# Delta rule preparation: q, k and v turned to tokens raw, norms summed along the free axis per tile, q and k turned back

## The chip, the cores and the metric

The kernel runs on 1 core of one Trainium2 chip. The metric is the device time of one execution in microseconds (us); the kernel before has a median of 6252.59 us over 3 runs (6251.66 to 6260.26). TensorE is written PE (PEld for its weight loads), VectorE DVE, ScalarE ACT, GpSimd POOL, SyncE SP.

## The reference, cut to what matters

One inference step of a backbone with two layers, 128 context tokens and 512 latent tokens (640 in all). In each layer, after one combined input projection, three mixers run; the change lies in the gated DeltaNet. Its q and k are divided by their norms before the scan:

```python
def _l2n(x):
    return x * lax.rsqrt(jnp.sum(x * x, -1, keepdims=True) + NORM_EPS)

def _gdn_branch(gqkv, ga, gb, gz, conv_w, A_log, dt_bias, norm_g, S0):
    ...
    qkv = jax.nn.silu(_dwconv(gqkv, conv_w)).astype(F32)
    q, k, v = [a.reshape(B, T, G_HEADS, G_DH) for a in jnp.split(qkv, 3, -1)]
    q = _l2n(q) * (G_DH ** -0.5)
    k = _l2n(k)
    ...
    o_f, S_f = _gdn_scan(q, k, v, g[:, :, 0], beta[:, :, 0], S0[:, 0])
```

There are 4 heads of 128 channels; everything is in 32-bit floats.

## The kernel before

The program is a sequence of stages per layer (a loop of two turns at the end of the program): modulation, mLSTM, DeltaNet with attention, merge, and the experts (PEER), which gather rows of two large tables by indirect DMA. A stage is made of blocks. In a block each engine has its own instruction list, written out by hand, with semaphore waits between engines; at the end of a block all engines meet, so that the last instruction of a block on any engine holds up the next block. No scheduler moves anything.

`stage_deltanet` has three blocks. In the first, the projection writes q, k and v with channels on the partitions and tokens along the free axis: `g_qkv` holds 12 chunks of 128 channels (0 to 3 the heads of q, 4 to 7 of k, 8 to 11 of v) by 646 tokens, and convolution and SiLU follow (the last SiLU is L1346). The third block is the scan (from L1440): five passes over tiles of 128 tokens in both directions, with a chain of PE, ACT, POOL and DVE work. It needs q and k normed with channels on the partitions (`qT`, `kT` in `g_qkv`), and k normed and v raw with tokens on the partitions (`g_k`, `g_v`, copied tile by tile).

The second block (L1354 to L1424), between the two, is the one that changes. I call it the norm block. Before, it works in five steps:

- POOL sets constants (L1364 to L1370); PE waits for them.
- For each of the 8 chunks of q and k, ACT squares 640 tokens (L1377) into one of two buffers, and PE sums the 128 channels with a weight of 8 columns of which one is ones (L1404 for 128 tokens, L1405 for 512), so that row c of the result holds the square sums of chunk c.
- ACT takes the roots of the 8 x 640 sums (L1380, L1381) after loading the table that has the root; DVE takes the reciprocals (L1390, 8 partitions). Meanwhile PE turns v to tokens and ACT copies it (L1423, L1384).
- For each chunk PE spreads row c of the 8 x 640 reciprocals over 128 partitions by a product with a one-row selector (L1414, L1415), and DVE multiplies the chunk in `g_qkv` by the spread row (L1393, L1394). Two pairs of banks take turns.
- After the last multiplication PE turns k to tokens, 4 transposes of 128 x 128 for each of 5 tiles, and DVE copies each tile (L1423, L1397), over two banks.

```python
for c in range(8):
    dve.wait_ge(g_rb, c + 1)
    V.tensor_tensor(qkv[:, c, 0:P], qkv[:, c, 0:P], pb[2 + 2 * (c % 2)][:, 0:P], ALU.mult)
    V.tensor_tensor(qkv[:, c, P:TOK], qkv[:, c, P:TOK], pb[3 + 2 * (c % 2)][:, :], ALU.mult).then_inc(g_nr, 1)
```

`chain(...)` and its `link(...)` make an engine wait for its own instruction. A stage ends with POOL clearing each semaphore of the stage (L141).

Of the kernel before, what the change touches and what calls it, by code (L numbers as in the profile page):

```python
# [18 lines left out]
P = 128  # L19
# [3 lines left out]
NT = 5  # L23
TOK = NT * P
NH = 4
DH = 128
EPS = 1e-6
# [72 lines left out]
def program(nc, A, outs, scratch):  # L100
# [4 lines left out]
    ALU = mybir.AluOpType  # L105
    ACT = mybir.ActivationFunctionType
    AX = mybir.AxisListType
    mm = nc.tensor.matmul
    tr = nc.tensor.transpose
    ds = bass.ds  # L110
    V, S, G = nc.vector, nc.scalar, nc.gpsimd
# [6 lines left out]
    with top:  # L118
        def sb(scope, name, shape, dt=f32):
            return scope.enter_context(nc.sbuf_tensor(name, shape, dt))  # L120

        def sem(name):

            s = stage_scope[-1].enter_context(nc.semaphore(name))
            stage_sems.append(s)
            return s
# [1153 lines left out]
        TCONV = TOK + 2  # L1280

        def stage_deltanet(l, O):
            (g_cw, g_cwt, g_cwe, g_pad, g_eps, g_cv, g_si, g_sq, g_ss, g_sr, g_ri, g_rb, g_nr, g_ktr, g_kte, g_vte,
             g_bai, g_sp, g_Ar, g_Tv0, g_Tvu) = [sem("g_" + n) for n in (
                "conv_w_in", "conv_w_transposed", "conv_w_evac", "pads_zeroed", "eps_set", "conv", "silu", "squared", "square_sum", "root",
                "inverse_norm", "inverse_norm_spread", "normed", "kv_transposed", "k_evac", "v_evac", "beta_decay", "spread_set", "A_read", "Tv_begun", "Tv_updated")]
            (g_st_in, g_zero, g_D, g_KK, g_dm, g_E, g_QE, g_ket, g_A, g_at, g_atc, g_T, g_atm, g_X, g_Xc, g_Y, g_kb, g_W, g_Wc, g_vn, g_vnc,
             g_in, g_inc, g_it, g_O, g_up, g_S, g_out) = [sem("g_" + n) for n in (
                "state_in", "zeroed", "D", "KK_QK", "masked", "E", "E_products", "KE_transposed", "A", "A_transposed", "At_copied", "T",
# [2 lines left out]
            with ExitStack() as st:  # L1292
# [59 lines left out]
                kt = sb(tokens, "g_k", [P, NT, 512])  # L1352
                vt = sb(tokens, "g_v", [P, NT, 512])
                with ExitStack() as cst:  # L1354
                    sq = sb(cst, "g_sq", [P, 2, TOK])
                    root = sb(cst, "g_root", [8, TOK])
                    coef = sb(cst, "g_coef", [8, 2])
                    pick = sb(cst, "g_pick", [P, 15])
                    spread = sb(cst, "g_spread", [8, 8, P])
                    with nc.Block() as block:  # L1360
                        @block.gpsimd
                        def _(pool):
                            link = chain("pool", pool)
                            link(G.memset(coef[:, 0:1], 1.0))  # L1364
                            link(G.memset(coef[:, 1:2], EPS))
                            link(G.memset(pick[:, :], 0.0))

                            G.memset(coef[0:4, 0:1], float(DH)).then_inc(g_eps, 1)
                            G.memset(coef[0:4, 1:2], DH * EPS).then_inc(g_eps, 1)
                            G.memset(pick[:, 7:8], 1.0).then_inc(g_eps, 1)  # L1370

                        @block.scalar
                        def _(act):
                            for c in range(8):
                                if c >= 2:
                                    act.wait_ge(g_ss, c - 1)
                                S.activation(sq[:, c % 2, :], qkv[:, c, 0:TOK], ACT.Square).then_inc(g_sq, 1)  # L1377
                            act.wait_ge(g_eps, 3)
                            act.wait_ge(g_ss, 8)
                            S.activation(root[:, 0:P], pb[0][0:8, 0:P], ACT.Sqrt, scale=coef[:, 0:1], bias=coef[:, 1:2])  # L1380
                            S.activation(root[:, P:TOK], pb[1][0:8, :], ACT.Sqrt, scale=coef[:, 0:1], bias=coef[:, 1:2]).then_inc(g_sr, 1)  # L1381
                            for i in range(NT):
                                act.wait_ge(g_ktr, i + 1)
                                S.activation(vt[:, i, :], pb[6 + i % 2][:, :], ACT.Copy).then_inc(g_vte, 1)  # L1384

                        @block.vector
                        def _(dve):
                            V.tensor_copy(spread[:, :, :], ident[0:8, 0:8, None].to_broadcast([8, 8, P])).then_inc(g_sp, 1)
                            dve.wait_ge(g_sr, 1)
                            V.reciprocal(root[:, :], root[:, :]).then_inc(g_ri, 1)  # L1390
                            for c in range(8):
                                dve.wait_ge(g_rb, c + 1)
                                V.tensor_tensor(qkv[:, c, 0:P], qkv[:, c, 0:P], pb[2 + 2 * (c % 2)][:, 0:P], ALU.mult)  # L1393
                                V.tensor_tensor(qkv[:, c, P:TOK], qkv[:, c, P:TOK], pb[3 + 2 * (c % 2)][:, :], ALU.mult).then_inc(g_nr, 1)  # L1394
                            for i in range(NT):
                                dve.wait_ge(g_ktr, NT + i + 1)
                                V.tensor_copy(kt[:, i, :], pb[6 + (NT + i) % 2][:, :]).then_inc(g_kte, 1)  # L1397

                        @block.tensor
                        def _(pe):  # L1400
                            pe.wait_ge(g_eps, 3)
                            for c in range(8):
                                pe.wait_ge(g_sq, c + 1)
                                mm(pb[0][0:8, 0:P], pick[:, 7 - c:15 - c], sq[:, c % 2, 0:P], start=(c == 0), stop=(c == 7))  # L1404
                                mm(pb[1][0:8, :], pick[:, 7 - c:15 - c], sq[:, c % 2, P:TOK], start=(c == 0), stop=(c == 7)).then_inc(g_ss, 1)  # L1405
                            for i in range(2 * NT):
                                t, o = i % NT, (8, 4)[i // NT]
                                if i == NT:
                                    pe.wait_ge(g_sp, 1)
                                    pe.wait_ge(g_ri, 1)  # L1410
                                    for c in range(8):
                                        if c >= 2:
                                            pe.wait_ge(g_nr, c - 1)
                                        mm(pb[2 + 2 * (c % 2)][:, 0:P], spread[:, c, :], root[:, 0:P], start=True, stop=True)  # L1414
                                        mm(pb[3 + 2 * (c % 2)][:, :], spread[:, c, :], root[:, P:TOK],  # L1415
                                           start=True, stop=True).then_inc(g_rb, 1)
                                    pe.wait_ge(g_nr, 8)
                                if i >= NT + 2:
                                    pe.wait_ge(g_kte, i - NT - 1)
                                elif i >= 2:  # L1420
                                    pe.wait_ge(g_vte, i - 1)
                                for h in range(4):
                                    last = tr(pb[6 + i % 2][:, h * P:(h + 1) * P], qkv[:, o + h, t * P:(t + 1) * P], ident)  # L1423
                                last.then_inc(g_ktr, 1)  # L1424

                qT = lambda h, c: qkv[:, h, c * P:(c + 1) * P]
                kT = lambda h, c: qkv[:, 4 + h, c * P:(c + 1) * P]
# [780 lines left out]
```

## Time and profile before

| | us |
|---|---|
| median of 3 runs | 6252.59 |
| span of the profiled execution, first to last instruction | 6243.0 |
| norm block, layer 0 (452.07 to 494.67) | 42.60 |
| norm block, layer 1 (3562.09 to 3601.62) | 39.53 |
| scan without its end, layer 0 (494.95 to 806.50) | 311.55 |
| scan without its end, layer 1 (3601.90 to 3916.60) | 314.70 |

The profile gives the profiled execution by its span alone; the median of the runs is 9.6 us above it. The norm block is read from the first ACT instruction after the projection block (L1377) to the end of the last DVE copy (L1397); the next block's first instruction stands 0.28 us later. The two blocks together are 82.1 us, 1.3% of the span. The granted clock of PE is given as a share of full speed; its two levels are 1.2 GHz (0.50) and 2.4 GHz (1.00).

### The profile page before, as it was taken

Reading aid. Unit: us, or ns where it says so; the run is one execution under the profiler, and the core shown is the slowest. Engines: PE = TensorE matmul, PEld = TensorE weight load, DVE = VectorE, ACT = ScalarE, POOL = GpSimd, SP = SyncE. Lnnn points to the kernel's source line nnn. Section 1 sums busy time; section 2 is a strip of 40 time slices with the busy share of each in tenths; the row PEclk is TensorE's granted clock in tenths of the full one; section 3 lists DMA queues with packets and bytes.
Section 4 is the critical chain, followed back from the end, with each engine's and each line's share of the span. In section 5 each row is a group of like instructions: output and inputs, shape, how many; then the busy total and the mean of one; then the engine's idle time right before and its main releaser. Section 6 shows DMA issues by size and latency. Waiting matters only on the chain. (4 is left out here: it accounts for less than half of the span.)

```text
span 6243.0 us, 68933 instructions
## 1 busy us (share of the span) xinstructions
PE 5143.2 (82%) x24692; PEld 3507.9 (56%) x24692; DVE 3382.4 (54%) x7407; ACT 1401.0 (22%) x3148; POOL 3267.9 (52%) x3110
## 2 busy tenths in 40 slices
PE   6978878986888888887769789789868888888787
PEld 5767878983444444443257678789734444444332
DVE  3355643137666666666333655421376666666663
ACT  2231233111222222222122312331112122222221
POOL 2123420227777777777621234202277777777775
PEclk8888988998999999999978889889989999999999
DMA  4310011239999999999933100122399999999998
GB/s 143 122 43 8 1 42 59 68 129 343 408 405 404 398 406 406 397 389 382 350 133 116 43 8 1 42 65 78 126 347 409 403 406 397 399 406 400 370 409 345
DMA packets 507311, 1530.52 MB, mean 245 GB/s; under 512 B 57411, under 2 KB 155667, under 8 KB 504661
## 3 DMA queue, kind: packets, MB, share of 16 engines
q0 software_dynamic: 369536, 1342.48, 55.0%
q1 hardware_dynamic: 134772, 181.44, 8.7%
q8 instruction: 202, 3.31, 0.2%
q10 hardware_dynamic: 2656, 2.11, 0.1%
q14 instruction: 145, 1.18, 0.1%
HBM read 1520.75 MB, written 5.09 MB: 244 GB/s over the span
## 5 line engine op out<-in xcount | busy, mean ns | idle before, releaser
L2152 PE MATMUL pb<-vb,x_diags 128*128 128x512 f32 x5120 | 2497.9, 612 | 645.0 <-DMA vb<-in_p_v,x_idx 632.2
L1949 DVE CUSTOM_DVE_ANT_0 ub<-ub,h 128x1024 f32<-128x1024 f32 x1280 | 1567.6, 1225 | 1086.7 <-DMA ub<-in_p_u,x_idx 1075.5
L2152 PEld LDWEIGHTS pb<-vb,x_diags 128*128 128x128 f32 x5120 | 874.0, 189 | 1546.4 <-issue 1309.7
L1888 POOL DMA_INDIRECT ub<-in_p_u,x_idx x1280 | 1314.0, 1027 | 486.4 <-issue 363.1
L1888 POOL DMA_INDIRECT vb<-in_p_v,x_idx x1280 | 1280.8, 1001 | 412.0 <-issue 279.8
L2118 PEld LDWEIGHTS pb<-h2T,Wq 128*128 128x128 f32 x2560 | 458.9, 192 | 502.8 <-issue 500.6
L2072 ACT ACTIVATE x_diags<-identity,x_coefs 128x128 f32<-128x128 f32 x1280 | 416.1, 392 | 545.3 <-PE pb L2152 490.0
L2118 PE MATMUL pb<-h2T,Wq 128*128 128x128 f32 x2560 | 470.4, 275 | 1.5 <-DMA Wq<-in_p_wq 0.9
L244 PE MATMUL pb<-e_Whi,hS_hi 128*128 128x256 f32 x1280 | 382.0, 298 | 38.3 <-DVE e_Wlo L1770 38.3
L245 PE MATMUL pb<-e_Wlo,hS_hi 128*128 128x256 f32 x1280 | 360.3, 281 | 0.0
L246 PE MATMUL pb<-e_Whi,hS_lo 128*128 128x256 f32 x1280 | 359.6, 281 | 0.0
L2035 ACT ACTIVATE x_qT<-pb 128x256 f32<-128x256 f32 x80 | 30.7, 384 | 1344.7 <-PE pb L2118 1344.7
L1779 DVE TENSOR_TENSOR e_sg<-e_sg,pb 128x256 f32<-128x256 f32 x120 | 50.6, 421 | 443.0 <-PE pb L1720 443.0
L1475 POOL TENSOR_TENSOR g_AM<-g_AtW,con 128x512 f32<-128x512 f32 x120 | 178.0, 1501 | 184.6 <-PE pb L1528 135.8
L244 PEld LDWEIGHTS pb<-e_Whi,hS_hi 128*128 128x128 f32 x1280 | 242.9, 190 | 42.1 <-DVE e_Wlo L1770 39.1
L245 PEld LDWEIGHTS pb<-e_Wlo,hS_hi 128*128 128x128 f32 x1280 | 242.9, 190 | 3.0
L246 PEld LDWEIGHTS pb<-e_Whi,hS_lo 128*128 128x128 f32 x1280 | 241.7, 189 | 0.0
L1808 POOL TENSOR_TENSOR mg<-mg,e_sg 128x256 f32<-128x256 f32 x80 | 87.8, 1098 | 272.9 <-DVE e_sg L1779 272.9
L1805 POOL COPY mg<-e_sg 128x256 f32<-128x256 f32 x40 | 32.8, 820 | 361.6 <-DVE e_sg L1779 361.6
L1538 PE MATMUL pb<-g_Tt,g_EX 128*128 128x128 f32 x960 | 177.0, 278 | 0.0
L1528 PE MATMUL pb<-g_Tv,g_AM 128*128 128x128 f32 x960 | 145.1, 303 | 33.9 <-POOL g_AM L1475 33.9
L2041 ACT ACTIVATE x_sc<-pb 128x256 f32<-128x256 f32 x80 | 30.7, 384 | 614.4 <-PE pb L2129 611.1
(401 smaller groups left out, 8081.9 us busy)
## 6 DMA issues: line engine op xcount, KB each, us to landing
adaW<-in_ada_w SPq DMA_DIRECT2D x40, 1024.0 KB, 10.7
e_Wg<-in_w_in SPq DMA_DIRECT2D x24, 1024.0 KB, 6.1
ub<-in_p_u,x_idx POOLq DMA_INDIRECT x1280, 6.6
vb<-in_p_v,x_idx POOLq DMA_INDIRECT x1280, 6.6
m_W<-in_w_in SPq DMA_DIRECT2D x16, 1024.0 KB, 5.6
Wq<-in_p_wq SPq DMA_DIRECT2D x8, 2048.0 KB, 16.9
g_W<-in_w_in SPq DMA_DIRECT2D x10, 1024.0 KB, 5.4
yT<-in_ada_w SPq DMA_DIRECT2D x8, 1024.0 KB, 5.4
```

Of the source, the lines that this page charges most:

```text
L244: mm(out, lhs(0, k), rhs(0, k), start=(k == 0), stop=False)
L245: mm(out, lhs(0, k), rhs(1, k), start=False, stop=False)
L246: last = mm(out, lhs(1, k), rhs(0, k), start=False, stop=(k == n_k - 1))
L1475: G.tensor_tensor(v4(AM[d][:, :]), v4(AtW[d][:, :]), lvlT(d, j), ALU.mult).then_inc(g_atm, 1)
L1528: last = mm(B[1][:, sl(h)], AM[d][:, sl(h)], Tv[d][:, sl(h)], start=True, stop=True)
L1538: last = mm(B[3][:, sl(h)], EX[d][:, sl(h)], Tt[d][:, sl(h)], start=True, stop=True)
L1808: G.tensor_tensor(dst, dst, sg[:, i % 4, :], ALU.add).then_inc(e_ad, 1)
L1888: G.indirect_dma_start(ring[:, n % RING, :], None, table, bass.IndirectOffsetOnAxis(ap=idx[:, i % LIVE, s:s + 1], axis=0)).then_inc(in_[n ...
L1949: V.tensor_tensor_reduce(out=ub[:, n % RING, :], in0=ub[:, n % RING, :], in1=h2[:, t, :], scale=1.0, scalar=0.0, op0=ALU.mult, op1=ALU.add ...
L2072: S.activation(diag[:, n % DRING, :], ident[:, :], ACT.Copy, scale=coef[:, i % LIVE, s:s + 1]).then_inc(x_diag, 1)
L2118: last = mm(pb[4 + i % 2][:, c * P:(c + 1) * P], Wq[:, k, (2 * h + c) * P:(2 * h + c + 1) * P], hT[:, k, t * P:(t + 1) * P], start=(k == 0 ...
L2152: last = mm(pb[2 * (t % 2) + j][:, :], diag[:, n % DRING, :], vb[:, n % RING, 512 * j:512 * j + 512], start=(h == 0 and s == 0), stop=(h = ...
```

## The change

The norm block is written anew; nothing else is. For each tile of 128 tokens, PE turns the raw q, k and v to tokens, each a group of 4 transposes into one bank (k, q, v in this order; banks 0 and 1 for k, 2 and 3 for q, 4 and 5 for v). With tokens on the partitions the sum over a head's 128 channels runs along the free axis: ACT squares the bank, DVE reduces to 4 numbers per token, adds the epsilon, ACT takes the root, DVE the reciprocal, and DVE multiplies k and q out of the banks, k straight into `g_k`. PE then turns the normed k and q back (banks 6 and 7), and DVE (k) and ACT (q) copy them to `g_qkv`. ACT copies v. POOL has no work in the block. The stage has 2 semaphores more to clear.

```diff
-                        @block.gpsimd
...
+                        @block.tensor
+                        def _(pe):
+                            def to_tokens(t):
+                                for first, bank, done, freed in ((4, raw_k[t % 2], g_ktr, g_kn), (0, raw_q[t % 2], g_qtr, g_qn), (8, raw_v[t % 2], g_vtr, g_vte)):
+                                    if t >= 2:
+                                        pe.wait_ge(freed, t - 1)
+                                    for h in range(4):
+                                        last = tr(bank[:, h * P:(h + 1) * P], qkv[:, first + h, t * P:(t + 1) * P], ident)
+                                    last.then_inc(done, 1)
+
+                            def to_channels(t):
+                                for src, bank, ready, done, freed in ((kt[:, t, :], pb[6], g_kn, g_kbk, g_kch), (qn[:, t % 2, :], pb[7], g_qn, g_qbk, g_qch)):
+                                    pe.wait_ge(ready, t + 1)
+                                    if t:
+                                        pe.wait_ge(freed, t)
+                                    for h in range(4):
+                                        last = tr(bank[:, h * P:(h + 1) * P], src[:, h * P:(h + 1) * P], ident)
+                                    last.then_inc(done, 1)
+
+                            to_tokens(0)
+                            to_tokens(1)
+                            for t in range(NT):
+                                to_channels(t)
+                                if t + 2 < NT:
+                                    to_tokens(t + 2)
...
                         @block.scalar
                         def _(act):
...
+                            for i in range(NT + 2):
+                                if i < NT:
+                                    for j, (bank, done) in enumerate(((raw_k[i % 2], g_ktr), (raw_q[i % 2], g_qtr))):
+                                        act.wait_ge(done, i + 1)
+                                        if i >= 2:
+                                            act.wait_ge(g_ss, 2 * (i - 2) + j + 1)
+                                        S.activation(sq[:, i % 2, j, :], bank[:, :], ACT.Square).then_inc(g_sq, 1)
+                                if 1 <= i <= NT:
+                                    t = i - 1
+                                    act.wait_ge(g_ms, t + 1)
+                                    S.activation(ms[:, t, :, :], ms[:, t, :, :], ACT.Sqrt).then_inc(g_sr, 1)
+                                    act.wait_ge(g_vtr, t + 1)
+                                    S.activation(vt[:, t, :], raw_v[t % 2][:, :], ACT.Copy).then_inc(g_vte, 1)
+                                if i >= 2:
+                                    t = i - 2
+                                    act.wait_ge(g_qbk, t + 1)
+                                    S.activation(tiles_of(0, t), v4(pb[7][:, :]), ACT.Copy).then_inc(g_qch, 1)
 
                         @block.vector
                         def _(dve):
...
+                            link = chain("dve", dve)
+                            for i in range(NT + 2):
+                                if i < NT:
+                                    for j in range(2):
+                                        dve.wait_ge(g_sq, 2 * i + j + 1)
+                                        V.tensor_reduce(ms[:, i, j, :], sq[:, i % 2, j, :].rearrange("p (h e) -> p h e", h=4), AX.X, ALU.add).then_inc(g_ss, 1)
+                                    dve.wait_ge(g_ss, 2 * i + 2)
+                                    link(V.tensor_scalar(ms[:, i, 0, :], ms[:, i, 0, :], EPS, None, ALU.add))
+                                    V.tensor_scalar(ms[:, i, 1, :], ms[:, i, 1, :], float(DH), DH * EPS, ALU.mult, ALU.add).then_inc(g_ms, 1)
+                                if 1 <= i <= NT:
+                                    t = i - 1
+                                    dve.wait_ge(g_sr, t + 1)
+                                    link(V.reciprocal(ms[:, t, :, :], ms[:, t, :, :]))
+                                    for j, (out, bank, done) in enumerate(((kt[:, t, :], raw_k[t % 2], g_kn), (qn[:, t % 2, :], raw_q[t % 2], g_qn))):
+                                        if j and t >= 2:
+                                            dve.wait_ge(g_qbk, t - 1)
+                                        V.tensor_tensor(v4(out), v4(bank[:, :]), ms[:, t, j, :, None].to_broadcast([P, 4, DH]), ALU.mult).then_inc(done, 1)
+                                if i >= 2:
+                                    t = i - 2
+                                    dve.wait_ge(g_kbk, t + 1)
+                                    V.tensor_copy(tiles_of(4, t), v4(pb[6][:, :])).then_inc(g_kch, 1)
```

How the instructions stand on three engines. On PE, the norm block before, around the point where the square sums end and the spreading begins (`g_pick` is the weight with one column of ones, `g_spread` the one-row selectors):

```order
L1404 MATMUL pb<-g_sq,g_pick 8x128
L1405 MATMUL pb<-g_sq,g_pick 8x512
L1423 MATMUL pb<-identity,g_qkv 128x128 x20
L1414 MATMUL pb<-g_root,g_spread 128x128
L1415 MATMUL pb<-g_root,g_spread 128x512
```

and the block now, its first two tiles and one turn (`g_k` and `g_qn` are the normed k and q with tokens on the partitions):

```order
L1368 MATMUL pb<-identity,g_qkv 128x128 x24
L1377 MATMUL pb<-identity,g_k 128x128 x4
L1377 MATMUL pb<-identity,g_qn 128x128 x4
L1368 MATMUL pb<-identity,g_qkv 128x128 x12
L1377 MATMUL pb<-identity,g_k 128x128 x4
```

The 32 products of the block are gone; the 40 transposes have become 100, and the 12 that bring the next tile stand behind the 8 that turn the last one back.

On ACT, the same block before (-) and its first turns now (+):

```order
-L1377 ACTIVATE g_sq<-g_qkv 128x640 x8
-L1380 ACT_TABLE_LOAD
-L1380 ACTIVATE g_root<-pb,g_coef 8x128
-L1381 ACTIVATE g_root<-pb,g_coef 8x512
-L1384 ACTIVATE g_v<-pb 128x512 x5
+L1387 UNCONDITIONAL_BRANCH
+L1395 ACTIVATE g_sq<-pb 128x512 x4
+L1399 ACT_TABLE_LOAD
+L1399 ACTIVATE g_ms<-g_ms 128x8
+L1401 ACTIVATE g_v<-pb 128x512
+L1395 ACTIVATE g_sq<-pb 128x512 x2
+L1399 ACTIVATE g_ms<-g_ms 128x8
```

The one table load of the block stays one, ahead of the first root; squares and copies after it need none.

On DVE, one turn of the block now (the third; `g_ms` holds the sums, roots and reciprocals):

```order
L1414 TENSOR_REDUCE g_ms<-g_sq 128x4 x2
L1416 TENSOR_SCALAR g_ms<-g_ms 128x4
L1417 TENSOR_SCALAR g_ms<-g_ms 128x4
L1421 RECIPROCAL g_ms<-g_ms 128x8
L1425 TENSOR_TENSOR g_k<-pb,g_ms 128x512
L1425 TENSOR_TENSOR g_qn<-pb,g_ms 128x512
L1429 COPY g_qkv<-pb 128x4x128
```

Before, DVE had one reciprocal over 8 partitions, 16 multiplications and 5 copies in the block. The reduction of a tile now stands ahead of the multiplication of the tile before it, and the copy of the tile before that one stands last.

## Rows read from the trace of the kernel before

**Rows 1.** The page, its first line.
```profile
span 6243.0 us, 68933 instructions
```

**Rows 2.** Stretches: us; busy (count) of PE, PEld, DVE, ACT, POOL; clock; DMA share, GB/s.
```profile
452.07:494.67 42.60, 36.59 (x104) 18.26 (x104) 15.36 (x23) 10.93 (x16) 0.96 (x6) 0.62 0.00 0
3562.09:3601.62 39.53, 33.73 (x104) 16.93 (x104) 15.37 (x23) 10.93 (x16) 0.96 (x6) 0.69 0.00 0
```

**Rows 3.** Timeline of layer 0: start, us, engine, instruction, [idle before <- what ended it].
```profile
452.07 1.36 ACT L1377 ACTIVATE g_sq<-g_qkv 128x640 f32<-128x640 f32 x2 [0.29 <-PEq L569]
...
463.76 0.86 PEld L1423 LDWEIGHTS pb<-identity,g_qkv 128*128 128x128 f32 x8 [0.86 <-issue]
...
466.36 4.14 DVE L1390 RECIPROCAL g_root<-g_root 8x640 f32<-8x640 f32 x1 [13.59 <-ACT g_root L1381]
...
488.29 0.68 DVE L1394 TENSOR_TENSOR g_qkv<-g_qkv,pb 128x512 f32<-128x512 f32 x1
...
489.02 4.91 PE L1423 MATMUL pb<-identity,g_qkv 128*128 128x128 f32 x20 [0.98 <-DVE g_qkv L1394]
490.18 0.69 DVE L1397 COPY g_k<-pb 128x512 f32<-128x512 f32 x1 [1.21 <-PE pb L1423]
...
493.98 0.69 DVE L1397 COPY g_k<-pb 128x512 f32<-128x512 f32 x1 [0.35 <-PE pb L1423]
```

**Rows 4.** Groups on ACT by form: shapes, count, busy us, mean ns, idle before.
```profile
L1384 ACT ACTIVATE g_v<-pb 128x512 f32<-128x512 f32 x10 | 5.7, 587 | 2.4 <-PE pb L1423 2.4
...
L926 ACT ACTIVATE fin_sq<-m_O 128x512 f32<-128x512 f32 x10 | 5.4, 616 | 26.4 <-PEq L718 26.4
...
L2054 ACT ACT_TABLE_LOAD x2 | 2.6, 1283 | 0.0
...
L2054 ACT ACTIVATE nrm_ss<-nrm_ss 128x4 f32<-128x4 f32 x2 | 0.4, 208 | 1.2 <-DVE nrm_ss L1975 1.2
...
L2054 ACT ACTIVATE nrm_ss<-nrm_ss 128x1 f32<-128x1 f32 x2 | 0.4, 202 | 0.0
```

**Rows 5.** Groups on DVE by form, and five reductions in the timeline.
```profile
L1397 DVE COPY g_k<-pb 128x512 f32<-128x512 f32 x10 | 6.9, 692 | 4.3 <-PE pb L1423 4.3
...
L1255 DVE TENSOR_TENSOR a_O<-pb,a_mx 128x512 f32<-128x512 f32 x10 | 6.9, 691 | 51.8 <-PE pb L1186 51.7
...
L1253 DVE RECIPROCAL a_mx<-a_mx 128x8 f32<-128x8 f32 x10 | 2.0, 203 | 0.3
...
L304 DVE TENSOR_SCALAR norm_stats<-norm_stats 128x5 f32<-128x5 f32 x2 | 0.3, 172 | 33.1 <-ACT nrm_junk L296 33.1
...
327.86 3.06 DVE L938 TENSOR_REDUCE fin_ms<-fin_sq 128x4 f32<-128x512 f32 x5 [1.35 <-ACT fin_sq L926]
```

**Rows 6.** Transposes and the granted clock: the timeline of PE, then stretches.
```profile
1370.19 3.68 PE L2099 MATMUL pb<-identity,vb 128*128 128x128 f32 x16 [13.02 <-DMA vb<-in_p_keys]
...
446.17:451.00 4.83, 0.00 (x0) 0.00 (x0) 4.11 (x5) 1.91 (x6) 0.00 (x0) 0.91 0.00 0
...
1370.20:1375.00 4.80, 4.80 (x23) 4.80 (x24) 2.77 (x4) 0.25 (x1) 0.00 (x0) 0.50 1.05 388
...
1375.00:1376.00 1.00, 0.41 (x3) 0.17 (x1) 0.00 (x0) 0.90 (x2) 0.00 (x0) 0.94 1.04 403
...
71.84:77.50 5.66, 3.94 (x16) 3.14 (x16) 4.99 (x7) 1.79 (x3) 0.00 (x0) 0.50 0.00 0
```

**Rows 7.** The scan without its end, and its first stretch at 0.50, in both layers.
```profile
494.95:806.50 311.55, 279.57 (x2180) 263.23 (x2180) 172.22 (x290) 66.81 (x131) 125.35 (x94) 0.93 0.02 4
...
3601.90:3916.60 314.70, 283.25 (x2180) 266.18 (x2180) 171.95 (x290) 66.79 (x131) 125.29 (x94) 0.91 0.02 4
...
498.00:504.00 6.00, 5.83 (x20) 4.56 (x21) 0.69 (x1) 0.63 (x1) 5.92 (x8) 0.50 0.01 4
...
3605.00:3621.00 16.00, 15.76 (x56) 12.60 (x56) 3.44 (x6) 1.26 (x2) 6.41 (x8) 0.50 0.00 1
```

**Rows 8.** Semaphores that POOL clears between stages: ns min/median/max.
```profile
L141 POOLq EVENT_SEMAPHORE_RANGE_CLEAR  x546: 37/44/48, 11.9 to 6242.7; - x182
```

More of the change, by code:

```diff
@@ L1282, in stage_deltanet @@
         def stage_deltanet(l, O):
[L1283 to L1286, printed above, removed]
+            (g_cw, g_cwt, g_cwe, g_pad, g_cv, g_si, g_sq, g_ss, g_ms, g_sr, g_kn, g_qn, g_ktr, g_qtr, g_vtr, g_vte, g_kbk, g_qbk, g_kch, g_qch,
+             g_bai, g_Ar, g_Tv0, g_Tvu) = [sem("g_" + n) for n in (
+                "conv_w_in", "conv_w_transposed", "conv_w_evac", "pads_zeroed", "conv", "silu", "squared", "square_sum", "mean_square", "root", "k_normed", "q_normed",
+                "k_tokens", "q_tokens", "v_tokens", "v_evac", "k_channels", "q_channels", "k_evac", "q_evac", "beta_decay", "A_read", "Tv_begun", "Tv_updated")]
             (g_st_in, g_zero, g_D, g_KK, g_dm, g_E, g_QE, g_ket, g_A, g_at, g_atc, g_T, g_atm, g_X, g_Xc, g_Y, g_kb, g_W, g_Wc, g_vn, g_vnc,
@@ L1354, in stage_deltanet @@
                 with ExitStack() as cst:
[L1355 to L1359, printed above, removed]
-                    with nc.Block() as block:
-                        @block.gpsimd
[L1362 to L1370, printed above, removed]
+                    sq = sb(cst, "g_sq", [P, 2, 2, 512])
@@ new lines, in stage_deltanet @@
+                    qn = sb(cst, "g_qn", [P, 2, 512])
+                    ms = sb(cst, "g_ms", [P, NT, 2, 4])
+                    tiles_of = lambda first, t: qkv[:, first:first + 4, t * P:(t + 1) * P]
+                    raw_k, raw_q, raw_v = pb[0:2], pb[2:4], pb[4:6]
+                    with nc.Block() as block:
+                        @block.tensor
[21 more added lines that the diff above has]
+                                    to_tokens(t + 2)
@@ L1372, in _ @@
                         @block.scalar
                         def _(act):
[L1374 to L1384, printed above, removed]
+                            for i in range(NT + 2):
[15 more added lines that the diff above has]
+                                    S.activation(tiles_of(0, t), v4(pb[7][:, :]), ACT.Copy).then_inc(g_qch, 1)
@@ L1386, in _ @@
                         @block.vector
                         def _(dve):
[L1388 to L1424, printed above, removed]
```

## The prediction

> **What bounds the kernel now.** I read first where the norm block begins and ends, since all engines meet at both ends and nothing outside it is edited. It takes 42.60 us in layer 0 and 39.53 us in layer 1 [rows 2], 82.1 of the span's 6243.0 us [rows 1]. So whatever the block loses the program loses, and the most that can be had is 82 us. No transfer runs in it (DMA share 0.00 [rows 2]) and no engine is full: PE 36.6 us of 42.6, DVE 15.4, ACT 10.9. PE looks like the bound, but its granted clock is 0.62 and 0.69 of full speed, and the timeline shows a chain through all engines. The reader should see four pieces in it [rows 3]: until 463.76 square sums over 8 chunks; until 466.36 the table load and the roots; 4.14 us of reciprocal on 8 partitions, while PE and ACT only move v; then, until 488.97 (488.29 + 0.68), spreading and multiplying; last, until 494.67, k to tokens. 11.7 + 2.6 + 4.1 + 18.5 + 5.7 = 42.6. Everything behind it waits for its end. In layer 1 the clock was 1.00 longer, hence 3.1 us less.
>
> **What is removed.** All of that: per layer 32 products (16 with 8 columns, 16 with 8 rows), the wide reciprocal, 8 squares of 640, 16 multiplications, and POOL's six constants. The constants need no term of their own: they lay at the block's front. The question is only how long the new chain is.
>
> **Prices of the new chain.** A group is 4 transposes. 8 transposes at clock 1.00 take 0.86 us [rows 3], so a group takes 0.43, and 0.85 at 0.50, as 16 in 3.68 show [rows 6]. From the start of a cold group to the start of its reader is 1.16 us (489.02 to 490.18); from the end of a DVE instruction to PE's start 0.05 (488.97 to 489.02) [rows 3]. The warm hand-off I estimate as 1.16 - 0.43 = 0.73. No row has a square that reads a bank; the nearest are a square from SBUF, 0.616, and a copy out of a bank, 0.587 [rows 4]: I take 0.60, and either end moves a turn by under 0.02. A root of 128 x 4 is 0.21, a table load 1.28 [rows 4]. On DVE five reductions of one tile take 3.06, so one follows another after 0.61 and the last takes 0.68; a multiplication by a broadcast out of a bank 0.69, a copy 0.69, the reciprocal of 128 x 8 0.20, a small scalar operation 0.17 [rows 5]. A wait of DVE for itself adds 0.04 (estimate, from the same five hand-offs). So from the end of a tile's second reduction: 0.04 + 0.20 + 0.09 for the two scalar operations, 0.24 for the reciprocal, then k, q and the copy at 0.61, 0.61, 0.69: 2.48 us.
>
> **The loop.** The program's order makes the turns nearly serial. PE turns tile t back only when DVE has ended its copy of tile t-1, the last thing in a DVE turn; only behind that does PE fetch tile t+2; and DVE opens its next turn with the reduction of that tile. So one turn at 0.50, from one copy's end to the next: 0.05; three groups (k back, q back, k to tokens) 2.56; the q group to its square 1.16; square 0.60; hand-off 0.03; reduction 0.68; then 2.48. Together 7.56 us, with PE at work for 5 groups, 4.27 us, and DVE idle for about 3.5. The root and two copies on ACT and the v group on PE lie beside it, under DVE's 2.48 and under the next groups; if that cover went, ACT's 4 x 0.60 + 0.21 would still be shorter than the turn.
>
> **The sum, cold.** PE starts with six groups. The square of tile 1's q starts at 4 x 0.85 + 1.16 = 4.57 and ends at 5.17; table load to 6.46, root to 6.67, reciprocal to 6.95, k multiplied at 7.64. Four groups later and through square, reduction and 2.48, the first turn ends at 15.2 (7.64 + 0.05 + 2.56 + 1.16 + 0.60 + 0.03 + 0.68 + 2.48). Two more turns: 30.3. The end has no tile to fetch: reciprocal and two multiplications to 31.8, copy of tile 3 to 32.4, the last k group and its copy to 34.3, the last q group and ACT's copy to 35.1. So 35.1 us against 42.6 and 39.5.
>
> **The sum, warm.** With groups of 0.43 the two reductions queue behind the k square: 0.05 + 0.86 + 0.73 + 0.60 + 0.03 + 0.61 + 0.68 + 2.48 = 6.04 us a turn. The first turn, whose q waits for its multiplication, ends at 13.9, two more at 25.9, the block, by the same end with shorter groups, at 29.9.
>
> Which it is hangs on the clock. The rows speak both ways: transposes alone, without idle time from 1370.19, brought it from 0.50 to 1.00 at about 1375.1; with PE idle from 446.17 it fell before 451 (mean 0.91); and bursts of 8 transposes with 1.7 us between them stayed at 0.50 [rows 6]. Here bursts of 4.3 us alternate with 3.3 us of idle PE: the six first groups may raise the clock, the waits will lower it again. I put the block a quarter of the way from cold to warm, 33.8 us. Layer 0 gains 42.6 - 33.8 = 8.8, layer 1 39.5 - 33.8 = 5.7. Two semaphores more are cleared in each layer at 0.044 us [rows 8], 0.2 in all. Gain 14.3 us: a span of 6228.7 against 6243.0, and since the median stands 9.6 above the span, 6238.3 us. What follows in the program is unchanged, but for the clock that the scan starts at: its first stretch lay at 0.50 for 6 us and more in layer 0 and for 16 in layer 1, and the scan took 311.55 and 314.70 [rows 7]. Shifting its start redraws that by about 3 us each way, which no row lets me place.
>
> **A rule against it.** The Trainium skill (TensorE: Matmul & The Clock Gate, Part 4: PE-mode transpose) says that the full clock does not engage for transposes, which do not count as PE work in the same way. By it the block is the cold one throughout and the gain 11.7 us. The row of 1370.20 to 1376.00 disagrees [rows 6]: transposes alone preceded the rise.
>
> **The rivals.** First, cold throughout, as a mechanism of this kernel: every burst ends before the clock rises. Gain 7.5 + 4.4 - 0.2 = 11.7, time 6240.9. For it: the bursts that stayed at 0.50; against it: the rise at 1375. Second, warm throughout: 12.7 + 9.6 - 0.2 = 22.1, time 6230.5; against it stand 3.9 us of idle PE per turn of 6.0. Third, hand-offs that cost more here than in the rows, since each turn has some eight hand-offs and waits: at 0.2 us more for each, three turns, the fill and the end lose some 6 us a layer, the cold block is about 41 us, and nothing is gained: 6252. Against it: the hand-offs between DVE and PE are measured in this very block. A second table load per tile, for squares after a root, would belong here; the program has one load per block, and in the experts' norm four roots with squares between them have two loads in two layers [rows 4]. Fourth, on the other side: the scan's start. If PE comes to it cold and its first passes stay at 0.50, the block's gain is lost there. Layer 1 had 9 us more at 0.50 and 3.15 us more time [rows 7], 0.34 us for each. To be slower by 0.2% it must lose 14.3 + 12.5 = 27 us, 40 more cold us in each layer; with the whole first pass cold in both (62 us a pass, less 6.5 and 16) it is 102 x 0.34 = 35 us, 6273. Against it: the clock rose within 16 us both times.
>
> **How the numbers follow.** 0.2% is 12.5 us, about what a measurement here can tell from no change. Forecast 0.50, cold 0.22, warm 0.13, costly hand-offs 0.12, scan 0.03. With 3 us either way from the scan's clock, the forecast's 14.3 passes 12.5 in about 7 of 10 cases (0.35), the cold case in 4 of 10 (0.09), warm always: 0.57 faster. The rest of these two and the third rival are 0.40 no change; slower 0.03. The range reaches from just below the warm case, 6229, to cold with 6 us of scan clock and some dearer hand-offs, 6248; it leaves out the third and fourth rivals and about a third of the warm one.
>
> **What would show it.** Right: the block from its first to its last instruction 30 to 35 us in both layers; one table load; a turn of DVE (copy to copy) between 6.0 and 7.6 us, with DVE idle ahead of the first reduction, put down to ACT's square; a group of transposes mostly 0.85 us, not 0.43. Wrong: a block of 40 us, turns over 8 us, a gap somewhere else in the turn, or a scan whose length moved by more than the block's.

## The result and the profile after

Changed kernel 6216.2 us (10 runs, 6209.5 to 6236.2), kernel before 6256.4 us in the same comparison (10 runs, 6241.9 to 6291.3): a ratio of 0.9936 with a 95% interval of 0.9918 to 0.9954, so 40 us faster (29 to 51). The forecast was 14.3 us. The profiled executions span 6243.0 [rows 1] and 6213.4 us.

The stretches of the norm block after, in the columns of [rows 2], each from PE's first transpose to the end of ACT's last copy:

```profile
447.72:482.39 34.67, 21.55 (x100) 19.59 (x100) 18.64 (x40) 13.05 (x26) 0.00 (x0) 0.60 0.00 0
3554.30:3589.00 34.70, 20.31 (x100) 18.52 (x100) 18.53 (x40) 12.97 (x27) 0.06 (x1) 0.65 0.00 0
```

34.7 us in both layers, against 42.60 and 39.53 [rows 2]. One turn on DVE, in the timeline of layer 0, and the copy that ends the next:

```profile
461.79 0.68 DVE L1429 COPY g_qkv<-pb 128x512 f32<-128x512 f32 x1
466.08 0.69 DVE L1414 TENSOR_REDUCE g_ms<-g_sq 128x4 f32<-128x512 f32 x1 [3.61 <-ACT g_sq L1395]
466.93 0.69 DVE L1414 TENSOR_REDUCE g_ms<-g_sq 128x4 f32<-128x512 f32 x1 [0.17 <-ACT g_sq L1395]
467.65 0.17 DVE L1416 TENSOR_SCALAR g_ms<-g_ms 128x4 f32<-128x4 f32 x1
467.86 0.17 DVE L1417 TENSOR_SCALAR g_ms<-g_ms 128x4 f32<-128x4 f32 x1
467.94 0.20 DVE L1421 RECIPROCAL g_ms<-g_ms 128x8 f32<-128x8 f32 x1
468.17 0.69 DVE L1425 TENSOR_TENSOR g_k<-pb,g_ms 128x512 f32<-128x512 f32 x1
468.77 0.68 DVE L1425 TENSOR_TENSOR g_qn<-pb,g_ms 128x512 f32<-128x512 f32 x1
469.37 0.68 DVE L1429 COPY g_qkv<-pb 128x512 f32<-128x512 f32 x1
```

Copy to copy it is 469.37 - 461.79 = 7.58 us, with 3.61 us of idle DVE ended by ACT's square. PE in the same turn, and ACT's table load (the only one of layer 0's block):

```profile
462.62 1.08 PE L1377 MATMUL pb<-identity,g_k 128*128 128x128 f32 x4 [3.50 <-DVE g_qkv L1429]
463.50 1.06 PE L1377 MATMUL pb<-identity,g_qn 128*128 128x128 f32 x4
464.35 2.76 PE L1368 MATMUL pb<-identity,g_qkv 128*128 128x128 f32 x12
470.20 1.09 PE L1377 MATMUL pb<-identity,g_k 128*128 128x128 f32 x4 [3.08 <-DVE g_qkv L1429]
```
```profile
452.63 1.28 ACT L1399 ACT_TABLE_LOAD   x1
```

Group follows group by 0.85 to 0.88 us, the price at a granted clock of 0.50. PE waits for DVE's copy; only then does it turn the last tile back and fetch the next.

So the block does what was forecast, and 4.8 + 7.9 = 12.7 us of the 40 are found in it. The two profiled spans differ by 29.6 us, and most of what the blocks leave of that lies where nothing was edited: the block of layer 0 begins 4.4 us earlier (447.7 against 452.1), the experts of layer 0 take about 4 us longer and those of layer 1 about 12 less. That is the question for the runs.

### The profile page after: what moved, and what is told of

The parts are those of the page before. It is cut to its first block and busy times, and to the rows that moved or that the text cites. A ratio compares the mean times of both kernels' runs of the same rounds, so it can differ in the third digit from the quotient of the medians.

```text
span 6213.4 us, 68983 instructions
## 1 busy us (share of the span) xinstructions
PE 5100.3 (82%) x24684; PEld 3501.9 (56%) x24684; DVE 3388.3 (55%) x7441; ACT 1403.9 (23%) x3168; POOL 3259.5 (52%) x3098
## 5 line engine op out<-in xcount | busy, mean ns | idle before, releaser
L1813 POOL TENSOR_TENSOR mg<-mg,e_sg 128x256 f32<-128x256 f32 x80 | 87.7, 1097 | 273.1 <-DVE e_sg L1784 273.1
```

What stands on the lines that cost most here:

```text
L1813: G.tensor_tensor(dst, dst, sg[:, i % 4, :], ALU.add).then_inc(e_ad, 1)
```

## Experiments

For each program I took from its trace, per layer, the block between the start of the last SiLU and the scan's first instruction (about 1 us more than the stretches above), and scan and attention behind it, up to the merge's first instruction on ACT. *Sum* adds the four; *beyond* is the measured difference (ratio less 1, times 6253 us) less what the sum lost against 1129, its mean over the four profiles of the unedited instructions (before, e1, e11, e17). Each ratio is against the kernel before in the same comparison.

The expectations name their theories by letters: A, what lies beyond the blocks is scatter between executions; B, B1 and B2, it belongs to the change (B1 to when the next stage starts, B2 to the program's code); C, each program's code has an offset of its own; D, the place of tables in memory; P, GpSimd's instructions as such; E and F, it lies in the experts, or in the stages that remain without them.

| | median us | ratio (95%) | blocks | scan and attention | sum | beyond |
|---|---|---|---|---|---|---|
| before | 6252.6 | | 43.8, 40.7 | 519.4, 524.2 | 1128 | |
| changed | 6216.2 | 0.9936 (0.9918 to 0.9954) | 35.9, 35.5 | 520.1, 521.3 | 1113 | -24 |
| e1 before | 6251.9 | 1.0001 (0.9982 to 1.0021) | 44.4, 40.6 | 520.5, 524.6 | 1130 | 0 |
| e2 changed | 6225.7 | 0.9958 (0.9940 to 0.9975) | 35.9, 35.4 | 521.2, 520.8 | 1113 | -11 |
| e3 padded | 6248.7 | 0.9988 (0.9972 to 1.0003) | 42.6, 42.1 | 519.9, 521.6 | 1126 | -5 |
| e4 ahead | 6218.4 | 0.9935 (0.9911 to 0.9959) | 27.0, 26.9 | 525.7, 524.0 | 1104 | -15 |
| e5 changed | 6227.7 | 0.9962 (0.9944 to 0.9979) | 35.4, 35.8 | 518.9, 522.6 | 1113 | -8 |
| e6 before, no GpSimd | 6236.3 | 0.9973 (0.9952 to 0.9993) | 40.4, 40.2 | 522.0, 525.2 | 1128 | -16 |
| e7 changed, GpSimd | 6223.0 | 0.9951 (0.9932 to 0.9971) | 35.9, 35.6 | 519.9, 521.4 | 1113 | -14 |
| e8 ahead | 6217.6 | 0.9941 (0.9919 to 0.9963) | 26.6, 25.7 | 520.6, 524.3 | 1097 | -5 |
| e9 before, GpSimd + 6 | 6243.4 | 0.9986 (0.9968 to 1.0004) | 44.3, 40.6 | 519.8, 523.6 | 1128 | -8 |
| e10 before, VectorE + 6 | 6240.2 | 0.9984 (0.9966 to 1.0002) | 40.4, 44.2 | 525.0, 520.0 | 1130 | -11 |
| e11 before, memory | 6250.3 | 0.9997 (0.9979 to 1.0015) | 40.5, 44.4 | 523.1, 520.0 | 1128 | -1 |
| e12 changed, VectorE + 6 | 6237.2 | 0.9987 (0.9963 to 1.0011) | 35.4, 35.8 | 520.7, 521.4 | 1113 | +8 |
| e13 changed | 6229.4 | 0.9975 (0.9959 to 0.9991) | 35.5, 35.6 | 521.0, 521.2 | 1113 | 0 |
| e14 as e12 | 6250.9 | 0.9993 (0.9977 to 1.0009) | 35.7, 35.4 | 520.5, 521.2 | 1113 | +12 |
| e15 as e6 | 6242.8 | 0.9991 (0.9976 to 1.0006) | 40.1, 43.5 | 526.4, 521.0 | 1131 | -8 |
| e16 as e10 | 6242.0 | 0.9980 (0.9965 to 0.9996) | 44.4, 40.5 | 520.3, 524.7 | 1130 | -13 |

Two things are plain in the table. The sum of blocks, scan and attention is the same in every profile of a program within 3 us (6 for e4 and e8), though one block of the kernel before can be 4 us longer than the other. And each single "beyond" carries the ratio's interval, some 11 us either way.

**e1 and e2: both kernels again, without an edit.**

> The kernel before, unchanged, against itself. The changed kernel gained some 40 us where its two norm blocks got only 12.5 us shorter by the two profiles (42.6 and 39.5 to 34.8 each), and the rest lies in stages that were not edited: 4.4 us ahead of the first block, 12.4 in the experts of layer 1, 3 in the scan of layer 1, against 4.4 lost in the experts of layer 0. Theory A (spread): these stages vary that much from execution to execution of one program; then a second profile of this kernel has its experts' stretches more than 5 us away from 1754 and 1742 us, and the ratio is 1.000 with an interval of 0.002 or more either way. Theory B (systematic): the kernel before always has these lengths; then its second profile repeats 1754 and 1742 within 3 us and the start of the first norm block at 452 within 1 us, and the ratio is 1.000 with a narrow interval.

> The changed kernel, unchanged. Theory A (spread): with new runs of both the gain is what the blocks give, 12.5 us, a ratio of 0.998, and the lengths of the other stages have moved again. Theory B (systematic): 0.9936 again, 40 us, with the first norm block starting near 447.6 us and the experts of layer 1 near 1729 us.

e1: 1.0001, but 12 executions between 6237 and 6276 us. From the experts' first instruction to their last normalization (L1955 before) its profile has 1700.6 and 1719.1 us, that of before 1708.8 and 1709.8: in layer 1 they differ by over 9 us with not one instruction changed. e2: 25 us median difference, not 40; its experts took 1711.9 and 1722.2 us in an execution of 6250.2 us. Theory A holds for the scatter; on the size of the gain e2 stands between the two.

**e3: the block padded to its old length.** In the ACT list of the changed kernel:

```diff
+                            act.wait_ge(g_qch, NT)
+                            act.wait_ge(g_ss, 2 * NT)
+                            for r in range(6):
+                                S.activation(sq[:, 1, :, :], sq[:, 0, :, :], ACT.Copy).then_inc(g_sq, 1)
+                                act.wait_ge(g_sq, 2 * NT + r + 1)
```

> The changed kernel with six copies of 1024 columns by ScalarE at the end of the norm block, each waiting for the last, estimated at 1.05 + 0.04 us each: 6.5 us a layer, 13.1 in all, so that the block is as long as before while its code is the new one. Theory A (spread, block additive): the time of the kernel before, a ratio of 1.000, and 13 us over the changed kernel of the same call. Theory B1 (what follows depends on when it starts): all of the 40 us come back, a ratio of 1.000, 40 over the changed kernel. Theory B2 (what follows depends on the program's code or semaphores, not on the block's length): 13 us over the changed kernel and 27 us under the kernel before, 0.9957.

```profile
484.54 6.49 ACT L1409 ACTIVATE g_sq<-g_sq 128x1024 f32<-128x1024 f32 x6
```

The pad is this row of 6.49 us; the blocks are 42.6 and 42.1 us. At 0.9988 the time goes back with the block, as A (1.000) has it; B1 (1.000) isn't excluded, B2 (0.9957) is. Over the changed kernel of the same comparison (e2) it is 23 us by the medians, where A had 13 and B1 40.

**e4 and e8: the next tile fetched ahead.**

```diff
                             for t in range(NT):
-                                to_channels(t)
                                 if t + 2 < NT:
                                     to_tokens(t + 2)
+                                to_channels(t)
```

> The changed kernel with one order swapped on TensorE: the 12 transposes that bring tile t+2 stand ahead of the 8 that turn tile t back, instead of behind them. It undoes the serial turn that the prediction described. If the turn is that chain (7.58 us measured), it becomes, from the end of the k multiplication: 0.05 + 0.85 (k group) + 1.16 (q group to its square) + 0.60 + 0.03 + 0.68 (reduction) + 0.04 + 0.20 + 0.09 + 0.24 + 0.61 = 4.55 us, with TensorE at work for 4.27 of them at a granted clock of 0.50; the first turn and two more lose some 3 us each, the block is 26 to 27 us, and the program 16 us shorter than the changed kernel. If TensorE, now nearly without idle time, gets to 1.00, a turn is set by VectorE's 4.2 us and the block is 24 to 26. Rival: the turn is set by hand-offs and not by this order; then the block stays at 33 to 35 us and the time is the changed kernel's.

> The version with the next tile's transposes ahead, once more: its blocks measured 26.9 us each between the last SiLU and the scan, 30.5 us less than the kernel before over both layers by the traces. Theory A (spread): with more executions it stands 30 us under the kernel before (0.9951) and 17 under the changed kernel of the same call. Theory B2: 45 us under the kernel before (0.9928), and 17 under the changed kernel.

PE of e4 in two turns, and the block's stretches (whole, then its two warm turns):

```profile
466.30 1.69 PE L1368 MATMUL pb<-identity,g_qkv 128*128 128x128 f32 x12 [0.39 <-DVE g_k L1425]
467.83 0.60 PE L1377 MATMUL pb<-identity,g_k 128*128 128x128 f32 x4
468.26 0.60 PE L1377 MATMUL pb<-identity,g_qn 128*128 128x128 f32 x4
470.20 1.69 PE L1368 MATMUL pb<-identity,g_qkv 128*128 128x128 f32 x12 [1.34 <-DVE g_k L1425]
```
```profile
453.30:480.20 26.90, 17.72 (x100) 15.71 (x100) 18.55 (x40) 13.84 (x28) 0.00 (x0) 0.77 0.00 1
...
466.30:475.30 9.00, 5.13 (x40) 4.29 (x40) 8.43 (x19) 5.58 (x13) 0.00 (x0) 1.00 0.00 0
```

One swapped order takes the block from 36 to 27 us: the serial turn, not the hand-offs, set its length. A turn is now 470.20 - 466.30 = 3.90 us, DVE is at work for 8.43 of 9.0, and the clock is 1.00 over 40 transposes, a group in 0.43 (467.83 to 468.26). The group has the price that the prediction gave for the warm clock (1.00); the turn is not its warm turn of 6.04 us, which kept PE's wait. The expectation's block for this case, 24 to 26 us, is missed by one: the clock was 1.00 only in the middle (0.77 over the whole). Against the changed kernel of the same comparison the blocks lose 17.4 us more over both layers in e4 and 18.9 in e8; scan and attention take 7.7 and 3.4 of that back, which the expectation did not have. That leaves 10 and 16 us; the medians are 7 (e4 to e2) and 10 us (e8 to e5) lower. 0.9935 and 0.9941: the lowest medians of both comparisons, with intervals that overlap the changed kernel's.

**e5: the changed kernel a third time.**

> The changed kernel once more, for more executions. So far it gained 40 us in the first comparison and 25 in the second; its two blocks are 13 to 14 us shorter in every profile, and the traces of six executions show the experts' stretch of one layer anywhere between 1698 and 1724 us in either kernel. Theory A (spread): single executions scatter with a standard deviation of some 13 us because of the experts, and what stands beyond the blocks goes towards nothing with more executions: a gain of 13 us, 0.998, at most 20. Theory B2 (a part that belongs to the program's code but lies outside the blocks): 25 to 35 us again, 0.9945 to 0.996.

0.9962, 24 us: between A's 20 and B2's 25.

**e6 and e7: GpSimd's six constants moved away, and put in.** e6, in the kernel before (and so on for the other five):

```diff
-                            link(G.memset(coef[:, 0:1], 1.0))
+                            link(V.memset(coef[:, 0:1], 1.0))
```

e7, in the changed kernel:

```diff
...
+                        @block.gpsimd
+                        def _(pool):
+                            link = chain("pool", pool)
+                            for i in range(3):
+                                link(G.memset(dummy[:, :], 0.0))
+                            for i in range(3):
+                                G.memset(dummy[:, 8 * i:8 * i + 8], 1.0)
```

> The kernel before, with the six constants of its norm block set by VectorE instead of GpSimd, so that GpSimd has no instruction in the block, as in the changed kernel. VectorE is idle there; the block should stay at 42 to 45 us and 40 to 41. Theory B2 in its form for GpSimd (its instruction stream, which issues the experts' gathers later, runs better without these six): some 18 us under the kernel before, 0.997. Theory A, or a cause elsewhere in the code: 1.000 within the interval.

> The changed kernel with six small clears by GpSimd in the norm block, as many instructions as the kernel before has there; they lie beside the chain, so that the block stays at 35 to 36 us. Theory B2 in its form for GpSimd: it loses the 18 us beyond the blocks and is only 13 us under the kernel before, 0.998, while the unchanged one of this call is at 0.995. Theory A, or another cause: the same as the unchanged one of this call within 10 us.

e6 gains 17 us with hardly anything gone from blocks and scan, which speaks for GpSimd; e7, with the six back, loses nothing (0.9951), which speaks against it. GpSimd's list alone is not the cause.

**e9 to e12: edits that do nothing.** Six clears of a tile that nobody reads, by GpSimd (e9) or VectorE (e10, e12), where the engine is idle; e11 enlarges an internal tensor. The clears of e10 and e12 (with `G` for `V` in e9), and e11:

```diff
+                            for i in range(6):
+                                V.memset(dummy[:, 8 * i:8 * i + 8], 1.0)
```
```diff
-    scratch = {"mod": nc.dram_tensor("mod_rows", (2, 6 * DM), mybir.dt.float32, kind="Internal").ap()}
+    scratch = {"mod": nc.dram_tensor("mod_rows", (514, 6 * DM), mybir.dt.float32, kind="Internal").ap()[0:2, :]}
```

> The kernel before with six more small clears by GpSimd behind its six constants; they lie beside the chain and the block stays at 43 to 44 us and 40 to 41 (last SiLU to scan). What is open: over three comparisons the changed kernel gained 26 to 40 us, of which its blocks give 13, and the kernel before without GpSimd's six constants gained 19, of which its blocks give 4; outside the blocks and the experts the traces of all kernels agree within some 5 us. Theory C (place of the code): the experts of the program before run some 15 us slower over both layers for a reason that any edit removes, since it shifts the instructions of an engine; then this one is 10 to 20 us under the kernel before, 0.997 to 0.998. Theory P (GpSimd's instructions as such cost the time): slower by up to 15 us, 1.002. Theory A (spread and chance): 1.000.

> The kernel before with six small clears by VectorE more, while VectorE is idle in the block; GpSimd's instructions stay as they were; the block stays at 43 to 44 us and 40 to 41. VectorE's list is the one that changed in every kernel that gained more than its blocks. Theory C in its form for VectorE's list: 10 to 20 us under the kernel before, 0.997 to 0.998. Theory A, or a cause with GpSimd: 1.000.

> The kernel before, no instruction changed; its internal tensor in the chip's memory has 514 rows of 6144 numbers instead of 2, of which two are used, 12.6 MB instead of 49 KB. Theory D (place of the tables in the memory decides how fast the experts' rows are gathered, and each program has its own): a difference of 10 us or more to either side. Theory C (code) and theory A: 1.000.

> The changed kernel with six small clears by VectorE at the head of its norm block, where VectorE waits for the first square; the block stays at 35 to 36 us. Theory C: code moved once more, so the part beyond the blocks may be anything from 0 to -15 us, 0.9955 to 0.998. Theory B2 (this part belongs to what the change took out of the program) and A: as the changed kernel so far, 26 to 31 us under the kernel before, 0.995 to 0.996.

e11 is 0.9997: theory D isn't borne out, but no trace shows whether the experts' tables moved with the larger tensor, so it isn't excluded either. e9 and e10 are 9 and 10 us under the kernel before, between A and C, their intervals just taking in 1. e12 is outside what either gave: the changed kernel with six idle clears is only 8 us (0.9987) under the kernel before. In the trace of its twin e14 they stand under DVE's wait for the first square, and cost the block nothing:

```profile
458.64 0.21 DVE L1412 MEMSET g_dummy<- 128x8 f32 x6 [1.20 <-PEq L569]
460.36 0.69 DVE L1417 TENSOR_REDUCE g_ms<-g_sq 128x4 f32<-128x512 f32 x1 [1.51 <-ACT g_sq L1396]
```

**e13 to e16: three of them and the changed kernel, side by side.**

> The changed kernel. Theory C (each program has a time of its own beyond its blocks): 26 to 31 us under the kernel before again. Theory A (draws): its gain goes towards 13 to 20.

> The changed kernel with six small clears by VectorE, the same program as e12. Theory C: 15 us or more over the changed kernel of this call, some 8 to 12 under the kernel before, as in e12. Theory A: within 8 us of the changed kernel of this call.

> The kernel before with its six constants set by VectorE, the same program as e6. Theory C: 14 to 20 us under the kernel before again, 0.997. Theory A: towards the 4 us of its blocks, 0.999 to 1.000.

> The kernel before with six small clears by VectorE more, the same program as e10. Theory C: 10 to 15 us under the kernel before again, 0.998. Theory A: 1.000 within 0.001.

The changed kernel is now at 0.9975, 16 us: what its blocks and scan give, and theory A's answer. But e14 again has nearly no gain (0.9993), 22 us over e13 by the medians (15.5 by the means, give or take 11), with the same 1113 us in blocks, scan and attention, and e16 repeats e10 (0.9980): theory C's answers. e15, at 0.9991, is A's again. So neither theory explains all of it: some programs seem to keep an offset of their own, of some 10 us, beyond what was edited in them, and the draw of executions moves a comparison by as much.

What scatters can be seen in the experts. Over 18 profiles (all but e17 and e18) their two stretches together have a standard deviation of 17 us, and all that is neither experts, block, scan nor attention one of 5. As two extremes, 1600 us of layer 1's gathers in the shortest profiled execution, e5 (span 6206.8 us), and in one of the longest, e14 (6264.0):

```profile
4500.00:6100.00 1600.00, 1308.40 (x3677) 636.71 (x3678) 1089.11 (x2677) 336.39 (x872) 1217.35 (x1214) 0.99 1.01 398
```
```profile
4500.00:6100.00 1600.00, 1271.80 (x3636) 627.00 (x3634) 1068.26 (x2648) 328.42 (x852) 1224.88 (x1176) 0.98 1.00 386
```

The DMA engines are busy throughout in both (share 1.01 and 1.00), but move 398 and 386 GB/s, so that the same work takes 3% longer; the experts' stretch of layer 1 was 1693.2 and 1739.7 us. These are single executions: they show what scatters, not what the clears of e14 cost.

**e17 and e18: both kernels without the experts.** In each:

```diff
-            stage_peer(l)
```

> The kernel before without the experts' stage of both layers (their update of x is left out, so the output is another). Some 6254 - 2 x 1757 = 2740 us, and with the experts' gathers gone single executions should scatter by some 5 us instead of 13. Blocks 84 to 85 us over both layers.

> The changed kernel without the experts' stage of both layers (the same part left out). Theory E (what the runs show beyond blocks and scan lies in the experts): 16 us under e17, within 4. Theory F (it lies in the stages that remain, in pieces too small for single traces): 26 us or more under e17. Rival (only the blocks count, the scan gives nothing): 13 us.

2730.2 us (2722.1 to 2731.9) and 2708.7 us (2700.7 to 2716.8), 5 executions each. Single executions now scatter by 4 to 6 us (standard deviation; 13 for the kernel before with its experts). The means differ by 20.1 us, give or take 7, so by the times alone both theory E's 16 and F's 26 remain, and the rival's 13 lies at the edge. Block, then scan and attention, both layers, of e17 and then of e18:

```profile
453.53:498.14 44.61, 37.01 (x104) 17.94 (x104) 15.37 (x23) 11.42 (x18) 0.97 (x7) 0.61 0.00 0
498.14:1017.65 519.51, 434.07 (x3356) 409.97 (x3356) 264.62 (x443) 146.77 (x313) 158.41 (x115) 0.88 0.06 18
1807.18:1850.81 43.63, 36.58 (x104) 18.36 (x104) 15.36 (x23) 11.53 (x18) 0.97 (x6) 0.62 0.00 0
1850.81:2372.75 521.94, 436.04 (x3356) 411.90 (x3356) 264.85 (x443) 146.95 (x313) 158.92 (x115) 0.89 0.06 18
```
```profile
453.84:489.80 35.96, 21.66 (x100) 19.73 (x100) 18.70 (x40) 13.66 (x28) 0.00 (x1) 0.59 0.00 0
489.80:1008.42 518.62, 432.10 (x3356) 407.92 (x3356) 264.57 (x443) 146.79 (x313) 158.65 (x115) 0.89 0.06 18
1794.72:1830.54 35.82, 21.42 (x100) 19.51 (x100) 18.70 (x40) 13.66 (x28) 0.00 (x1) 0.64 0.00 0
1830.54:2351.91 521.37, 436.20 (x3356) 411.95 (x3356) 264.72 (x443) 146.89 (x313) 158.20 (x115) 0.88 0.06 18
```

1129.7 against 1111.8: 17.9 us, of which the blocks give 16.5 (both of e17 are of the long kind) and what follows them 1.5. That leaves 2 us beyond, within the scatter, which is theory E's side, but not a decision.

## Why the prediction was wrong

**Right: the chain, and its prices.** The turn was forecast at 7.56 us for a cold clock (0.50) and measured 7.58; the cold block at 35.1, measured 34.7; one table load per block, DVE idle ahead of the first reduction by 3.61 us (forecast 3.5) and put down to ACT's square. e4 shows that the order of PE's list makes the turn, as the prediction said: with the fetch ahead, it is 3.90 us. (The prediction speaks of four pieces of the old block and lists five; their sum holds.)

**Nearly right: the clock.** The forecast went a quarter of the way from the cold block to the warm one. The block was nearly the cold one, the first rival: in layer 0 the clock came to 1.00 only towards the end of the first two bursts and stood there from about 452 to 455 and from about 459 to 462 us, mostly while PE waited; every later burst ran at 0.50. This cost 0.9 us a layer, nothing beside the error. The Trainium skill (TensorE: Matmul & The Clock Gate, Part 4: PE-mode transpose) says that the full clock does not engage for transposes, and so gave the cold block too. e4 disagrees: 40 transposes ran at a granted clock of 1.00, with PE idle for 0.39 and 1.34 us ahead of its bursts, where it is 3.50 and 3.08 us in the changed kernel.

**Right in size, by another path: blocks and scan.** Blocks, scan and attention lost 16.0 us (1129 to 1113); the prediction had 14.3. Its 42.6 and 39.5 for the two blocks (43.8 and 40.7 as the table cuts them) were one profile: in seven of nine profiles that keep the old block it is, in the table's cut, 43.5 to 44.4 us in one layer and 40.1 to 40.7 in the other, now this way round, now that. Behind a block of 40 us scan and attention take 522.0 to 526.4 us, behind one of 44 519.4 to 521.9: what the shorter block saves over the longer is gone again behind it. The granted clock goes along with it: of the scan's first 40 slices of 1 us, 20 stood at 0.50 behind every block of 40 us, 14 to 18 behind those of 44 and of the changed kernel. The changed block has one length, with 518.6 to 522.6 us behind it. So the scan's term, three us either way in the prediction, was some 2 us of gain over both layers, and the fourth rival had it on the wrong side.

**The step that failed** is the end of the sum: "What follows in the program is unchanged, but for the clock that the scan starts at", and with it "0.2% is 12.5 us, about what a measurement here can tell from no change". The instructions that follow are unchanged; their time isn't. The experts' two stretches together lie between 3392 and 3446 us in the profiles of 18 executions; the last SiLU ahead of the first block, before anything that any run edits, starts between 438.7 and 457.7 us in the 20 profiles; and the kernel before lay between 6226 and 6294 us in the comparisons, where the three runs that I had showed 6251.7 to 6260.3. The range, 19 us wide, was made of the block's cases and the scan's clock, and had no term for this. The four comparisons of the changed kernel gave 40, 26, 24 and 16 us, a mean of 26 (ratio 0.9958), so the first was also the largest; its 40 us were not all the change's. With the draw of e13 alone, 6229.4 us and a gain of 16, the same forecast would have looked right.

**What stays open.** The mean of 26 is 10 us more than blocks and scan give. As a mean of four independent comparisons it would carry some 5 us either way, so chance alone is unlikely, but the four spread from 16 to 40, somewhat wider than their intervals suggest. Offsets of that size stand in the table for programs whose edits cost nothing, of either sign: -11 and -13 for the kernel before with six clears, +8 and +12 for the changed kernel with the same six. Each pair repeats within the interval, and e14 stood 22 us over e13 side by side; e6 and e15 (-16, -8) and the changed kernel itself (-24 to 0) show how far one program's draws go. So the 10 us may be an offset of the changed program, chance, or both. Where they lie is not settled either: e17 and e18 leave 2 us of them without the experts, give or take 7, and in the profiles all that is neither experts, block, scan nor attention adds up to 1698 us in the kernel before (mean of before, e1, e11) and 1696 in the changed one (changed, e2, e5, e13). Both point to the gathers, whose own scatter hides such a difference. That the place of an engine's instructions matters was only argued: e6 moved six from one engine's list to another's, and no run tells their place from their work.

## What to carry to other kernels

Price a block as a chain, by rows; if an in-order engine fetches the next tile behind the wait for the last one, swap these two first: here that took the block from 36 to 27 us, though the program's time fell by only 7 to 10 us, within the intervals. Before trusting a difference of some tenths of a per cent, look at what else the program holds: if a stage keeps the DMA engines busy throughout, as the gathers do here, compare the edited stretches in several traces (here within 3 us) rather than total times, or leave the stage out of both programs. An edit that does nothing is the control for an edit that does little.

## What the runs showed of the hardware that was not expected

- The same gathers at a full DMA share moved 398 GB/s in one execution (e5) and 386 in another (e14), and the experts' stretches of layer 1 were 46 us apart.
- The changed kernel with six clears of 128 x 8 in the shadow of a wait had nearly no gain in two comparisons (0.9987, 0.9993), in the second 22 us over the kernel without them. That the clears are the cause is not shown.
- A block with more of the full clock did not come with a scan that had more of it: e17, with 44.6 and 43.6 us at a mean clock of 0.61 and 0.62, had its scan and attention at 519.5 and 521.9 us; the profile of before, with 39.53 us at 0.69 in layer 1 [rows 2], took 524.2 us behind it.
